# First attention's inputs loaded one stage earlier, its four blocks interleaved, and late weight copies issued in other places

**Profile.** One profiled execution on the slowest core, in us unless ns is written; L12 is line 12 of the kernel. 1 busy time (PEld: TensorE's weight loads), 2 busy tenths in 40 slices (PEclk: granted clock), 3 DMA queues, 4 the chain that ended last, 5 costly groups with the idle time before them and its releaser, 6 DMA issues.

```text
span 1409.5 us, 21202 instructions; the slowest of 8 cores (1392.5 to 1409.5 us)
## 1 busy us (share of the span) xinstructions
PE 1023.3 (73%) x6398; PEld 558.0 (40%) x6486; DVE 709.1 (50%) x1350; ACT 517.6 (37%) x1067; POOL 238.2 (17%) x201
## 2 busy tenths in 40 slices
PE   2456646554043364199999999999999998969994
PEld 1234323332021131044444454444454446738841
DVE  5875487784122232055554556545556645434444
ACT  4346545234134332054522454323365403332202
POOL 0546954010102301001210101110002101000000
PEclk9778778767575577599999999999999999999997
DMA  7556763998940199962434943345723335614422
GB/s 233 109 101 138 147 105 66 105 118 101 235 69 1 30 199 119 158 195 91 135 121 169 271 128 120 120 135 186 232 95 120 120 135 187 203 61 150 144 83 61
DMA packets 56588, 186.64 MB, mean 132 GB/s; under 512 B 12160, under 2 KB 18464, under 8 KB 55296
## 3 DMA queue, kind: packets, MB, share of 16 engines
q1 hardware_dynamic: 42944, 128.86, 29.8%
q0 software_dynamic: 13536, 56.43, 24.5%
HBM read 204.85 MB, written 37.03 MB: 172 GB/s over the span
## 4 chain that ended last, share of the span: by engine, by line
PE 45%; DVE 8%; ACT 6%; issue 5%; DMA 5%; another core or an unknown queue 3%; POOL 2%; DVEq 0%; ACTq 0%; POOLq 0%; SPq 0%
PE ps L2011 12%; PE ps L2031 11%; PE ps L1976 10%; PE ps L1989 3%; PE vv L1910 3%; ACT arena L1773 2%; POOL arena L1379 2%; DVE arena L1511 2%; DMA arena<-wcast 2%; DMA arena<-xo 2%; DVE arena L1522 1%; PE vv L1929 1%; DMA arena<-xs 1%; ACT arena L1856 1%
## 5 line engine op out<-in xcount | busy, mean ns | idle before, releaser
L2011 PE MATMUL ps<-arena 128*128 128x512 bf16 (+1 forms) x1730 | 313.1, 339 | 2.3 <-ACT arena L1817 0.7
L2011 PEld LDWEIGHTS ps<-arena 128*128 128x128 bf16 x1760 | 171.3, 99 | 131.8 <-issue 4.6
L1976 PE MATMUL ps<-arena 128*128 128x512 bf16 (+1 forms) x792 | 153.2, 350 | 57.5 <-DMA arena<-wcast 49.8
L2031 PE MATMUL ps<-arena 128*128 128x512 bf16 (+1 forms) x734 | 162.2, 379 | 0.8 <-issue 0.2
L1976 PEld LDWEIGHTS ps<-arena 128*128 128x128 bf16 x800 | 80.1, 101 | 125.2 <-issue 68.3
L1842 ACT ACTIVATE arena<-ps 128x512 f32<-128x512 f32 (+1 forms) x110 | 56.6, 514 | 169.2 <-PE ps L2011 155.5
L1646 DVE SCALAR_TENSOR_TENSOR arena<-ps,arena 128x512 f32<-128x512 f32 (+1 forms) x102 | 70.5, 691 | 90.6 <-PE ps L2031 87.5
L1379 POOL TENSOR_TENSOR arena<-arena 128x1024 bf16<-128x1024 f32 x32 | 60.6, 1895 | 305.4 <-DVE arena L1524 305.4
L2031 PEld LDWEIGHTS ps<-arena 128*128 128x128 bf16 (+1 forms) x748 | 72.0, 97 | 90.3 <-issue 4.7
L1618 DVE SCALAR_TENSOR_TENSOR arena<-arena,ps 128x512 f32<-128x512 f32 (+1 forms) x110 | 64.4, 585 | 84.9 <-ACT arena L1842 82.5
L925 PE MATMUL ps<-identb,arena 128*128 128x128 bf16 (+1 forms) x272 | 25.9, 252 | 106.0 <-DVE arena L478 106.0
(11 more groups left out here) (239 smaller groups left out, 1522.7 us busy)
## 6 DMA issues: line engine op xcount, KB each, us to landing
arena<-wcast SPq DMA_DIRECT2D x192, 512.0 KB, 4.3
wcast<-wst POOLq DMA_DIRECT2D x48, 512.0 KB, 14.3
arena<-xo POOLq DMA_DIRECT2D x32, 512.0 KB, 12.7
y<-arena POOLq DMA_DIRECT2D x16, 512.0 KB, 4.9
arena<-xp SPq DMA_DIRECT2D x14, 512.0 KB, 5.6
arena<-xo SPq DMA_DIRECT2D x13, 512.0 KB, 6.7
arena<-w_u SPq DMA_DIRECT2D x1, 2048.0 KB, 12.0
arena<-kd SPq DMA_DIRECT2D x8, 256.0 KB, 12.0
```

What stands on the lines that cost most here:

```text
L1976: ins = e.matmul(ps[:, 0:n], lhsT=w[:, kc, dc], rhs=x[:, kc, c0:c0 + n], start=(kc == 0), stop=(kc == nk - 1))
L2011: ins = e.matmul(ps[:, 0:n], lhsT=w[:, kc, ff * 128:(ff + 1) * 128], rhs=h2T[:, kc, lc:lc + n], start=(kc == 0), stop=(kc == 7))
L2031: ins = e.matmul(ps[0:rows, :], lhsT=hT[:, fgp * 8 + kc, j * 128:j * 128 + rows], rhs=wd[kc // 4][:, kc % 4, :], start=(kc == 0), stop=(kc ...
```

**Old kernel.**

| | us |
|---|---|
| median of three runs | 1413.23 (1412.72 to 1414.36) |
| the profiled execution | 1411.22, span of its slowest core (core 2) 1409.5 |
| spans of the eight cores | 1392.5 to 1409.5 |
| TensorE busy | 1023.3 (73% of the span) |
| VectorE, ScalarE, GpSimd busy | 709.1, 517.6, 238.2 |
| state-space stage | 0 to about 352 |
| first attention | about 352 to 509 |
| M(0), O(0), F(0), Dn(0) | 509 to 774 |

**Task.**

```python
def hybrid_layer(x, pos, attend, h0_re, h0_im, norm1_g, w_in, ...):
    h = rms_norm(x, norm1_g)
    proj = h @ w_in                      # q | k | v | u (state-space input) | gates
    q = rope_partial(q, pos); k = rope_partial(k, pos)
    attn_out, k_state, v_state = attend(q, k, v, attn_sinks)    # window of 128, sinks
    ssm_out, hr, hi = s5_branch(u, h0_re, h0_im, ...)           # diagonal scan, gelu, GLU
    merged = (sigmoid(gates[..., :D_MODEL]) * (attn_out @ w_branch_attn)
              + sigmoid(gates[..., D_MODEL:]) * (ssm_out @ w_branch_ssm))
    x = x + merged @ w_out
    h2 = rms_norm(x, norm2_g)
    x = x + (silu(h2 @ w_ffn_gate) * (h2 @ w_ffn_up)) @ w_ffn_down
    return x, k_state, v_state, hr, hi
```

**Change tried.** The x tiles of the first attention (xs_f), its projection weight (wqk), masks and sinks get a place at the end of the arena that the last part of the state-space stage doesn't use (the stage's own tiles are moved round for that). GpSimd issues the x and wqk loads in the state-space stage, behind waits for all that used the place, and ahead of its wait for TT; SP issues g1 and the constants behind its TT loads and a wait for the first x tile. xs goes into a tile of its own. In the first attention the scores of block j+1 stand ahead of the P transposes of block j, P takes banks 4 to 7 instead of 0 and 1, and the KSb transposes follow the last block. Copies 30 and 31 stand behind the sample windows, 32 to 39 behind the norms of the four blocks, 40 to 49 behind norms in F(0); a wait now comes every second pair, for all four copies before. The two window outputs move to the end of F(1).

The diff, cut to these parts:

```diff
+        AHEAD = ARW - 7168 - 281
...
+        apos["o"] = AHEAD
+        assert end_kept <= AHEAD, end_kept
+        mkn = carve([128, 256], BF16); mk0 = carve([128, 256], BF16)
+        smask = carve([128, 16]); sk8 = carve([128, 8]); sk8s = carve([128, 1])
+        xs_f = [carve([128, D]) for _ in range(4)]
+        wqk = carve([128, 8, 768], BF16)
...
+            e.wait_ge(S["xa_in0"], 16)
+            e.dma_start(out=g1t[:], in_=g1b).then_inc(S["g1_in"], 16)
+            for dst, src in ((mkn, mk_all), (mk0, mk_first), (smask, smp_mask), (sk8, sink_b), (sk8s, sink_s)):
+                e.dma_start(out=dst, in_=src).then_inc(S["ahead_in"], 16)
             e.wait_ge(S["carry"], mark.carry_end)
             e.dma_start(out=hre_o, in_=CARR).then_inc(S["h_out"], 16)
...
-            e.dma_start(out=wcast[n][:, 0:cols], in_=wst[n][:, 0:cols]).then_inc(S["cast%d" % (n // 2)], 16)
+            e.dma_start(out=wcast[n][:, 0:cols], in_=wst[n][:, 0:cols]).then_inc(S["cast%d" % (n // 4)], 16)
 
         def paced_casts(e, n):
-            e.wait_ge(S["cast%d" % (n // 2 - 2)], 32)
+            if n % 4 == 0:
+                e.wait_ge(S["cast%d" % (n // 4 - 1)], 64)
             cast(e, n); cast(e, n + 1)
...
+            e.wait_ge(S["u"], u_no(SMP) + 1)
+            e.wait_ge(S["sq"], SMP + 1)
+            ps_full(e, ("xt", SMP))
+            e.wait_ge(S["xn"], SMP + 1)
+            e.wait_ge(S["kv0_out"], 2)
+            e.wait_ge(S["phasor0"], 2)
+            e.wait_ge(S["wd"], 8)
+            e.wait_ge(S["disc_act"], 5)
+            e.wait_ge(S["disc"], mark.disc_end)
+            e.wait_ge(S["bdiag"], 2)
+            e.wait_ge(S["kd_out"], 16)
+            for j in range(4):
+                e.dma_start(out=xs_f[j], in_=xo[j * 128:j * 128 + 128, :].rearrange("(c s) d -> s c d", s=16)).then_inc(S["xa_in%d" % j], 16)
+            e.dma_start(out=wqk, in_=w_qkv).then_inc(S["wqk_in"], 16)
             e.wait_ge(S["tt_in"], 128)
-            for n in range(18, 34, 2):
+            for n in range(18, 30, 2):
                 paced_casts(e, n)
...
+        apos["o"] = at_h2T
+        xsm = carve([128, D])
...
             dense(("QT",) + key)
+        plan_s(0)
         for j in range(4):
-            plan_s(j)
-            if j == 0:
-                dense(("kst", 0)); dense(("kst", 1))
-            plan_pt(j)
+            if j < 3:
+                plan_s(j + 1)
+            dense(("PT", j, 0)); dense(("PT", j, 1))
             dense(("AV", j))
+        dense(("kst", 0)); dense(("kst", 1))
...
         def main_sp(e):
-            e.dma_start(out=g1t[:], in_=g1b).then_inc(S["const2_in"], 16)
-            for dst, src in ((g2t, g2b), (gft, gfb), (mkn, mk_all), (mk0, mk_first), (smask, smp_mask), (sk8, sink_b), (sk8s, sink_s)):
+            for dst, src in ((g2t, g2b), (gft, gfb)):
                 e.dma_start(out=dst, in_=src).then_inc(S["const2_in"], 16)
 
             for n, key in enumerate(wkeys):
                 if n < 50:
-                    e.wait_ge(S["cast%d" % (n // 2)], 32)
+                    e.wait_ge(S["cast%d" % (n // 4)], 64 if n < 48 else 32)
                 if n >= 8:
...
+        LATE_CASTS = [(40, 42), (44, 46), (48,), ()]
...
-            e.dma_start(out=wqk, in_=w_qkv).then_inc(S["wqk_in"], 16)
-
             def x_load(key):
                 n = x_no[key]
-                if n >= 4:
-                    e.wait_ge(S["xn2"], ring_no[("XT",) + x_at[n - 4]] + 1)
-                e.dma_start(out=xs_f[n % 4][0:rows_at(key), :], in_=xrow(row0_at(key))).then_inc(S["xa_in%d" % (n % 4)], 16)
-
-            for key in first_attn(0)[0:4]:
-                x_load(key)
+                e.wait_ge(S["xn2"], ring_no[("XT",) + x_before(n)] + 1)
+                e.dma_start(out=xs_f[n % 4], in_=xrow(row0_at(key))).then_inc(S["xa_in%d" % (n % 4)], 16)
+
+            e.dma_start(out=xsm[0:NS, :], in_=xs).then_inc(S["xsm_in"], 16)
             e.dma_start(out=KSb[0:112, :, :], in_=kwin[:, 1:113, :].rearrange("b j e -> j b e")).then_inc(S["smp_ld"], 16)
             e.dma_start(out=VSb[0:112, :, :], in_=vwin[:, 1:113, :].rearrange("b j e -> j b e")).then_inc(S["smp_ld"], 16)
             e.dma_start(out=KSb[112:127, :, :], in_=kwin[:, 113:128, :].rearrange("b j e -> j b e")).then_inc(S["smp_ld"], 16)
             e.dma_start(out=VSb[112:127, :, :], in_=vwin[:, 113:128, :].rearrange("b j e -> j b e")).then_inc(S["smp_ld"], 16)
-            x_load((0, 4))
+            paced_casts(e, 30)
             e.wait_ge(S["kwin_f"], mk["kwin_smp"])
             e.dma_start(out=kws_o[:, 127, :], in_=kvf2[0][0:NS, 0:128]).then_inc(S["smp_kv"], 16)
             e.dma_start(out=vws_o[:, 127, :], in_=kvf2[0][0:NS, 128:256]).then_inc(S["smp_kv"], 16)
             e.wait_ge(S["smp_kv"], 32)
             e.dma_start(out=KSb[127:128, :, :], in_=kws_o[:, 127:128, :].rearrange("b j e -> j b e")).then_inc(S["smp_ld"], 16)
             e.dma_start(out=VSb[127:128, :, :], in_=vws_o[:, 127:128, :].rearrange("b j e -> j b e")).then_inc(S["smp_ld"], 16)
-            for i in range(4):
-                row_norm(i, 0)
-                row_norm(i, 1)
-            e.dma_start(out=kws_o[:, 0:127, :], in_=kwin[:, 1:128, :]).then_inc(S["win_out"], 16)
-            e.dma_start(out=vws_o[:, 0:127, :], in_=vwin[:, 1:128, :]).then_inc(S["win_out"], 16)
+            for j in range(4):
+                row_norm(j, 0)
+                row_norm(j, 1)
+                paced_casts(e, 32 + 2 * j)
 
             def residual(ti, j):
                 e.dma_start(out=x1[0:NS if j == 4 else 128, j, :], in_=xrow(TOK if j == 4 else ti * 512 + j * 128)).then_inc(S["x1_in%d" % j], 16)
                 residual(0, j)
             for key in first_attn(1):
                 x_load(key)
-            for n in range(34, 50, 2):
-                paced_casts(e, n)
...
                         row_norm(4 * ti + 4 + i, 0)
                         row_norm(4 * ti + 4 + i, 1)
+                        if ti == 0:
+                            for n in LATE_CASTS[i]:
+                                paced_casts(e, n)
+                if ti == 1:
+                    e.dma_start(out=kws_o[:, 0:127, :], in_=kwin[:, 1:128, :]).then_inc(S["win_out"], 16)
+                    e.dma_start(out=vws_o[:, 0:127, :], in_=vwin[:, 1:128, :]).then_inc(S["win_out"], 16)
...
                 rotate(key)
             last("init")
+            row_max(0, 0)
+            row_max(0, 1)
             for j in range(4):
-                row_max(j, 0)
-                row_max(j, 1)
                 row_den(j, 0)
+                if j < 3:
+                    row_max(j + 1, 0)
                 row_den(j, 1)
+                if j < 3:
+                    row_max(j + 1, 1)
                 attn_out(j)
             sample_max()
...
                     qT_out(first_attn(0)[i - 1])
             qT_out((0, 4))
             for j in range(4):
-                if j == 0:
-                    for hb in range(2):
-                        pt = pt_full(e, ("kst", hb))
-                        e.activation(out=KST[:, hb * 8:(hb + 1) * 8, :].rearrange("p b k -> p (b k)"), in_=pt, func=AF.Copy).then_inc(S["kst"], 1)
-                        freed["kst", hb] = ("kst", up("kst"))
                 exps(j, 0)
+                if j:
+                    pt_out(j - 1)
                 exps(j, 1)
-                pt_out(j)
+            pt_out(3)
+            for hb in range(2):
+                pt = pt_full(e, ("kst", hb))
+                e.activation(out=KST[:, hb * 8:(hb + 1) * 8, :].rearrange("p b k -> p (b k)"), in_=pt, func=AF.Copy).then_inc(S["kst"], 1)
+                freed["kst", hb] = ("kst", up("kst"))
             e.wait_ge(S["smx"], mk["smx"])
...
             q_turn((0, 4))
+            scores(0)
             for j in range(4):
-                scores(j)
-                if j == 0:
-                    e.wait_ge(S["smp_ld"], 96)
-                    for hb in range(2):
-                        pt = pt_open(e, ("kst", hb))
-                        for bb in range(8):
-                            ins = e.transpose(out=pt[:, bb * 128:(bb + 1) * 128], in_=KSb[:, hb * 8 + bb, :], identity=identb[:])
-                        ins.then_inc(ps_sem(("kst", hb)), 1)
+                if j < 3:
+                    scores(j + 1)
                 p_turn(j)
                 weighted(j)
+            e.wait_ge(S["smp_ld"], 96)
+            for hb in range(2):
+                pt = pt_open(e, ("kst", hb))
+                for bb in range(8):
+                    ins = e.transpose(out=pt[:, bb * 128:(bb + 1) * 128], in_=KSb[:, hb * 8 + bb, :], identity=identb[:])
+                ins.then_inc(ps_sem(("kst", hb)), 1)
```

71 lines of the change are left out of this document (43 added, 28 removed).

**Predicted.** It took transfers to bound the kernel from 337 to 609 us: x and xs starting only behind the barrier, then copies in front of weights. -38 - 3 - 17 + 3 - 58 + 8 = -105 us gave 1308 from 1413.2; range 1284 to 1346.

**Effect.** The kernel now needs 7.4% less time.

The changed kernel takes 1307.42 us (median of four runs, 1307.0 to 1314.78) where the kernel before took 1413.23 beside it: a ratio of 0.9262, 95% interval 0.9221 to 0.9303. The forecast was 1308. Some executions of any kernel run at a lower granted clock and take longer; the times (medians) and ratios (of means) here leave them out.

The account below looks back on a forecast made before the run.

Parts of the forecast that it names:

- Part 1, gain 38: Barrier to first projection: loading x, projection weights and constants ahead of the barrier cuts 52.3 us to 14.3.
- Barrier, 349: End of the state-space stage: SP, held until small state outputs land as copies drain, passes at 349 us; gain 3.
- the price of the late TT: State-space stage: early loads delay the Toeplitz tables to 288 us; Y nearly catches up, with 15 us of slack before the barrier.
- Part 2, -17 and +3: First attention: overlapping four blocks takes 53 us instead of 70.3, gain 17; KSb transposes moved behind them lose 3.
- The wait for the sample rows: GpSimd ahead of the first attention norm: sample row writes land by 390 us, just when needed, at most 10 late.
- M(0), 42: First merge: with copies moved away it takes M(1)'s 38.4 us plus 3.5, instead of 100.4; gain 58.
- The 3.5 for the slow start: Start of M(0): 3.5 us added for beginning at the lower clock level, 1.2 GHz.
- F(0), loss 8: F(0): ten late copies slow weight loads to 11 us each, costing 8 us, between 0 and 30.
- The 58 of part 3: M(0): spreading copies and moving window outputs away gains 58 us, between 40 and 62.
- The sum: Whole kernel: gains of 38, 3, 17 and 58 less losses of 3 and 8 give -105 us, to 1308.
- All covered: Rival: barrier at 338 us and no stall in F(0), 1289 us in all; chance 0.11.
- The weights starve in F(0): Rival: casting queue stays full for 50 us, F(0) loses 30 instead of 8, 1345 us in all; chance 0.17.

Follow-up runs that it names:

- e1: Changed kernel with x tiles, projection weight, g1 and constants issued behind the barrier again, xs behind the sample windows: 1340.0 us, ratio 0.9505.
- e7: Changed kernel with every copy in its new place but paced by pairs as before: 1308.1 us, ratio 0.9287.
- e5: Kernel before with only its copies paced by fours instead of pairs, all loads in their old places: 1374.0 us, ratio 0.9740.
- e3: Changed kernel with copies 32 to 49 in one row behind the x tiles, window outputs behind the first attention's norms, still paced by fours: 1322.6 us.
- e8: Changed kernel with four copies fewer ahead of the barrier, x and projection weight behind the TT wait, copies 38 to 49 in F(0): 1303.6 us.
- e12: Changed kernel with x behind the TT wait, four copies fewer ahead of the barrier, copies 36 to 39 behind the next x tiles: 1301.7 us, ratio 0.9204.
- e4: Changed kernel with each of copies 40 to 49 issued twice, the second into an array nobody reads: 1350.5 us, ratio 0.9586.
- e9: Changed kernel with copies 32 to 49 in one row ahead of F(0), each pair waiting until the pair before has landed: 1333.7 us.
- e11: Changed kernel with x behind the TT wait, four copies fewer ahead of the barrier, copies 36 to 39 right behind the last block: 1316.3 us.
- e10: Changed kernel with x tiles and projection weight issued behind GpSimd's wait for TT instead of ahead of it: 1310.4 us, ratio 0.9261.

**Why the prediction held, and where it did not.**

- **Part 1, gain 38.** Right: 14.0 us from barrier to first projection on core 4 against the forecast's 14.3, and e1 brings the wait for xs back.
- **Barrier, 349.** The number was right, the reason wrong. Not the state outputs but GpSimd's own copies set it, by its DRAIN. In the kernel before both ended together, and the earlier trace rows could not tell them apart; the DRAINs of that trace do, 351.5 for GpSimd and 350.8 for SP. That the price of the late TT is hidden holds: the state-space work ended at 340.35 on core 4 and 342.40 on core 2, and the copies ended later still.
- **Part 2, -17 and +3.** The cycle of 12 and the period of 16.5 were close (12.3 and 16.6). The four blocks took 55.7 instead of 53. The first scores take 2.8 us, where the sum had 1.6 for them and 1.82 + 1.03 for those of the other blocks; and the two norms of the last block run one after the other behind both dens (3.74 us from 430.86), where the sum had one of 1.9. From first scores to M(0) the gain is 13.5 on core 2 (86.1 to 72.6), where the sum had 14. The wait for the sample rows, forecast as just fitting, had ended at 386, 6 us ahead of the first norm.
- **M(0), 42.** It took 45.1 on core 4. The term was mis-sized at its base: the 38.4 for M(1) is a window that began after M(1) did. M(1)'s first matmul stands at 767.6, not at 774, and from there to O(1) it is 45.2 us. The 3.5 for the slow start were too many, which hid part of that: the first 20 matmuls take 6.1 us instead of 4.5, and a wait of 1.5 us for ScalarE that M(1) has isn't in M(0). The mechanism, that M(0) is free of waits for weights once the copies are gone, was right.
- **F(0), loss 8.** This step failed: it lost 0.3. The prediction took 11 us for a load from the earlier trace rows, where two to four copies were always in flight, and held it for 44 us without a break in a kernel whose copies drain between groups. Beside a group a load does take 10 us; in the pauses it takes 2.2, and the ring covers the rest. e7 puts the old pacing back and finds up to 7 us; e5 shows the same wait worth some 37 us of M(0) in the kernel before.
- **What that hid.** The 58 of part 3 were credited to the places. The places alone do give them (e7), but so would the pacing give most of them (e3, e5). The diff's lines in `paced_casts` were read for what they cost at the barrier, and not for who uses the pauses.
- **The sum.** -105 forecast, -104 from slowest span to slowest span. It comes out so close by luck, by errors that cancel. From core 2 before to core 4 now M(1) starts 106.8 us earlier: F(0) is 7.7 better than forecast, M(0) 2.7, the blocks 2.5 and the projections 1 worse. The rest is another core: behind the start of M(1) core 4 takes 2.8 us more than core 2 did, in O(3), which is 33 to 38 us long on the cores of either kernel. Core 2 itself gained 109.
- **The rivals.** None came true as a whole; of "All covered" the half without a stall in F(0) did, and e8 and e12 reach its barrier. "The weights starve in F(0)" has a run now: it needs eight copies in flight (e4, +43 us).

**What to carry to other kernels.**

Where two queues share the DMA engines, ask not only how many bytes stand in front of a transfer but whether the other queue ever runs empty: letting a group drain before the next is issued gave the small packets 86 KB per us instead of 49, all of it in the pauses (268 KB per us). Two cures of one wait don't add, so undo each alone before crediting either. And a coarser wait on an engine's queue is paid by whatever stands behind it there: norms in e8 and e9, an x tile in e11.

**What the runs showed that was not expected.**

- Pauses in the copies matter, and not their number alone: e5 has the same copies, at the same places, as the kernel before and takes 35 us less by a wait that is stricter. The row itself is slower by it: its 16 copies are issued from 496.5 to 601.8 on core 1 of e5, from 494.1 to 582.7 on core 2 of the kernel before. The copies had time to spare, the weights had none.
- A stage's end follows the landing of the copies that GpSimd issued in it, though nothing in the kernel's own code waits for them there: GpSimd's DRAIN at the end of the block ends 1.3 to 1.5 us behind the last landing, and where it ends last (both kernels and e10) the barrier is 1.7 to 1.8 us behind that landing on all cores. In e8, where it ends earlier than VectorE's, the barrier follows VectorE.
